# The last third of the scan output, turned by VectorE in four pieces instead of by TensorE

**Profiler page.** One profiled execution on the slowest core, in us unless ns is written; L12 is line 12 of the kernel. 1 busy time (PEld: TensorE's weight loads), 2 busy tenths in 40 slices (PEclk: granted clock), 3 DMA queues, 4 the chain that ended last, 5 costly groups with the idle time before them and its releaser, 6 DMA issues.

```text
span 795.2 us, 9708 instructions
## 1 busy us (share of the span) xinstructions
PE 790.5 (99%) x3728; PEld 657.3 (83%) x3728; DVE 619.1 (78%) x940; ACT 434.7 (55%) x516; POOL 65.9 (8%) x94
## 2 busy tenths in 40 slices
PE   9999999999999999999999999999999999999998
PEld 5988888888888888888888888888888888888886
DVE  4698899887758788888978878768667778888862
ACT  5677774476437354454337676666653735445430
POOL 4010032310000000000000000114330000000000
PEclk9999999999999999999999999999999999999999
DMA  7854456533546665665546545443445566565551
GB/s 247 291 165 158 159 199 218 193 132 121 183 144 196 205 199 176 207 196 177 209 159 211 171 148 168 149 159 108 156 156 162 166 205 194 182 208 193 180 209 53
DMA packets 85453, 141.38 MB, mean 178 GB/s; under 512 B 3438, under 2 KB 50960, under 8 KB 85408
## 3 DMA queue, kind: packets, MB, share of 16 engines
q1 hardware_dynamic: 84416, 139.73, 52.7%
q10 hardware_dynamic: 608, 0.93, 0.3%
q0 software_dynamic: 384, 0.11, 0.1%
HBM read 139.68 MB, written 1.07 MB: 177 GB/s over the span
## 4 chain that ended last, share of the span: by engine, by line
PE 99%; DMA 0%; DVE 0%; DVEq 0%; issue 0%
PE acc L1378 29%; PE acc L1380 29%; PE acc L1379 29%; PE bank L1375 4%; PE acc L1600 1%; PE bank L1500 1%; PE bank L1545 1%; PE bank L1528 1%; PE bank L1573 1%; PE bank L1551 1%; PE bank L1563 1%; DMA xr<-in_x 0%; PE bank L1574 0%; PE bank L1552 0%; PE bank L1510 0%; PE bank L1506 0%
## 5 line engine op out<-in xcount | busy, mean ns | idle before, releaser
L1026 DVE TENSOR_TENSOR lo<-raw,hi 128x2048 fp32r<-128x2048 f32 (+2 forms) x129 | 291.5, 2266 | 62.1 <-ACT hi L695 60.9
L695 ACT ACTIVATE hi<-raw 128x2048 fp32r<-128x2048 f32 (+2 forms) x129 | 241.4, 1880 | 83.4 <-DMA raw<-in_ffn_w_gate_up 41.6
L1378 PE MATMUL acc<-lo,aT_hi 128*128 128x512 f32 (+1 forms) x660 | 257.6, 390 | 0.0
L1380 PE MATMUL acc<-hi,aT_lo 128*128 128x512 f32 (+1 forms) x660 | 253.9, 385 | 0.0
L1379 PE MATMUL acc<-hi,aT_hi 128*128 128x512 f32 (+1 forms) x660 | 253.5, 384 | 0.0
L1380 PEld LDWEIGHTS acc<-hi,aT_lo 128*128 128x128 f32 x660 | 123.9, 188 | 25.1
L1379 PEld LDWEIGHTS acc<-hi,aT_hi 128*128 128x128 f32 x660 | 124.0, 188 | 24.1 <-issue 0.2
L1378 PEld LDWEIGHTS acc<-lo,aT_hi 128*128 128x128 f32 x660 | 124.0, 188 | 24.1 <-issue 0.2
L1245 DVE STREAM_TRANSPOSE uT<-un 32x256 f32<-32x256 f32 (+1 forms) x192 | 79.4, 414 | 3.1
L1378 PE MATMUL acc<-lo,uT_hi 128*128 128x512 f32 x176 | 68.6, 390 | 0.0
L1380 PE MATMUL acc<-hi,uT_lo 128*128 128x512 f32 x176 | 68.5, 389 | 0.0
(11 more groups left out here) (217 smaller groups left out, 863.8 us busy)
## 6 DMA issues: line engine op xcount, KB each, us to landing
raw<-in_ffn_w_gate_up SPq DMA_DIRECT2D x88, 512.0 KB, 4.5
raw<-in_ffn_w_down SPq DMA_DIRECT2D x22, 1024.0 KB, 4.7
raw<-in_sb_w_in SPq DMA_DIRECT2D x20, 1024.0 KB, 4.9
raw<-in_ssd_w_in SPq DMA_DIRECT2D x14, 1024.0 KB, 5.1
raw<-in_mem_w_kv SPq DMA_DIRECT2D x8, 1024.0 KB, 5.0
raw<-in_ssd_w_out SPq DMA_DIRECT2D x8, 1024.0 KB, 4.8
raw<-in_sb_w_out SPq DMA_DIRECT2D x8, 1024.0 KB, 4.7
seg<-cs_rows SPq DMA_DIRECT2D x6, 384.0 KB, 5.1
```

The lines of the kernel that those rows point to most:

```text
L695: return nc.scalar.activation(out_, in_, func, **k)
L1026: v.tensor_tensor(lo[w % RING][:, c], raw[w % RING][:, c], hi[w % RING][:, c].bitcast(F), ALU.subtract).then_inc(lo_ready, 1)
L1378: mm(ps, stat_hi, mov_lo, start=first, stop=False)
L1380: return mm(ps, stat_lo, mov_hi, start=False, stop=last)
```

**Old kernel.**

| | before |
|---|---|
| time, median of 3 runs | 796.65 us |
| profiled execution | 797.15 us |
| its span | 795.2 us |
| TensorE busy | 790.5 us (99%) |
| VectorE busy | 619.1 us (78%) |
| ScalarE busy | 434.7 us (55%) |
| TensorE's share of the chain that ended last | 99% |
| granted TensorE clock | 1.00 |

**Computes.**

```python
def _ssd_mix(h, mem_n, w_in, conv_w, conv_b, dt_bias, a_log, d_skip, norm_g, w_out,
             mem_w_kv, mq_g, mk_g):
    ...
    y = y + d_skip.astype(jnp.float32)[:, None] * xs.astype(jnp.float32)
    y = y.reshape(b, s, SSD_INNER) * jax.nn.silu(z.astype(jnp.float32))
    gs = SSD_INNER // SSD_GROUPS
    y = _rmsnorm(y.reshape(b, s, SSD_GROUPS, gs), norm_g.reshape(SSD_GROUPS, gs))
    y = y.reshape(b, s, SSD_INNER).astype(h.dtype)
    o_mem = _memory_attention(q_mem, mem_n, mem_w_kv, mq_g, mk_g)
    return jnp.concatenate([y, o_mem], axis=-1) @ w_out

def reference(...):
    ...
        x = x + mix
        x = x + _swiglu(_rmsnorm(x, ffn_norm_g[i]), ffn_w_gate_up[i], ffn_w_down[i])
```

**Modification.**

`yT` 4 and 5 go. In their place VectorE turns tiles 8 to 11 of `y` in four pieces (`yq`), each of four transposes of 32x32 squares that write 32 partitions of the buffer `nat[0]`: three with unit 31, ahead of the low part of `yT` 3, and one with unit 32. ScalarE scales the four turned tiles into `oT_hi0` with unit 32 (`yh`), VectorE makes their `oT_lo0` with unit 33 (`yl`), and TensorE waits for that before the rows 8 and 10. A later user of `nat[0]` waits too.

```diff
@@ -172,7 +172,9 @@
     for b in range(4):
         at(U_DOWN0 + 5 + b, ("kq", b))
     at(U_DOWN0 + 9, ("kg",))
-    at(31, *[("yT", j) for j in range(3, 6)])
+    at(31, ("yq", 0), ("yq", 1), ("yq", 2), ("yT", 3))
+    at(32, ("yq", 3), ("yh",))
+    at(33, ("yl",))
     input_transposes(U_FFN0 - 1, 1)
     for l, u in ((0, U_FFN0), (1, U_FFN1)):
         for p in range(FFN_PAIRS):
@@ -207,7 +209,7 @@
 
 
 
-NO_BANK = ("ksq", "kq", "kg", "gate", "silu", "seg", "segm", "pn", "dt", "memsq", "memnorm", "sps", "zd", "hn", "hr", "hm", "tq", "ts")
+NO_BANK = ("yq", "yh", "yl", "ksq", "kq", "kg", "gate", "silu", "seg", "segm", "pn", "dt", "memsq", "memnorm", "sps", "zd", "hn", "hr", "hm", "tq", "ts")
 
 EARLY, MIDDLE = ("seg", "pn", "zd", "sps", "hn"), ("segm",)
 USES = {s: i for i, s in enumerate(s for u in sorted(PLAN) for s in PLAN[u] if s[0] not in NO_BANK)}
@@ -744,6 +746,7 @@
                     act.wait_ge(S("rstd"), 2)
                 if name == "qm1":
                     act.wait_ge(S("rstd"), 4)
+                    act.wait_ge(S("y_late"), 1)
                 if name in NAT_ORDER and NAT_ORDER.index(name) >= 2:
                     user = NAT[NAT_ORDER[NAT_ORDER.index(name) - 2]]
                     if user:
@@ -900,6 +903,12 @@
                         last = f(oT_hi0[:, 2 * j + q, :], T(step)[:, q * SEQ:(q + 1) * SEQ],
                                  scale=vcol[:, NORM_G + 2 * j + q:NORM_G + 2 * j + q + 1])
                     last.then_inc(S("yT_hi"), 1)
+                elif kind == "yh":
+                    act.wait_ge(S("y_turned"), 4)
+                    for j in range(4):
+                        last = f(oT_hi0[:, 8 + j, :], nat[0][:, j // 2, j % 2 * SEQ:(j % 2 + 1) * SEQ],
+                                 scale=vcol[:, NORM_G + 8 + j:NORM_G + 9 + j])
+                    last.then_inc(S("y_late_hi"), 1)
                 elif kind == "sc":
                     _, l, hp, t = step
                     i = SC_ORDER.index((l, hp, t))
@@ -1204,6 +1213,25 @@
                                                       vcol[:, g:g + 1], oT_hi0[:, 2 * j + q, :].bitcast(F),
                                                       ALU.mult, ALU.subtract)
                     read(step, last)
+                elif kind == "yq":
+                    b = step[1]
+                    if b == 0:
+                        dve.wait_ge(S("y_normed"), 2 * TOK)
+                        for h in range(2):
+                            wait_full(dve, ("hT", "km0", h))
+                    rows = y[:, :, D:D + 4 * P].rearrange("p t (j n) -> p t j n", n=P)
+                    cols_ = nat[0][:].rearrange("p a (b t n) -> p t (a b) n", b=2, n=P)
+                    for a in range(4):
+                        last = v.transpose(cols_[32 * b:32 * b + 32, :, :, 32 * a:32 * a + 32],
+                                           rows[32 * a:32 * a + 32, :, :, 32 * b:32 * b + 32])
+                    last.then_inc(S("y_turned"), 1)
+                elif kind == "yl":
+                    dve.wait_ge(S("y_late_hi"), 1)
+                    for j in range(4):
+                        last = v.scalar_tensor_tensor(oT_lo0[:, 8 + j, :], nat[0][:, j // 2, j % 2 * SEQ:(j % 2 + 1) * SEQ],
+                                                      vcol[:, NORM_G + 8 + j:NORM_G + 9 + j],
+                                                      oT_hi0[:, 8 + j, :].bitcast(F), ALU.mult, ALU.subtract)
+                    last.then_inc(S("y_late"), 1)
                 elif kind == "sc":
                     _, l, hp, t = step
                     i = SC_ORDER.index((l, hp, t))
@@ -1656,7 +1684,9 @@
                             steps(step)
 
             def wait_rows(step):
-                if step[0] == "gated":
+                if step[0] == "late":
+                    pe.wait_ge(S("y_late"), 1)
+                elif step[0] == "gated":
                     pe.wait_ge(S("pair_lo"), FFN_BLOCKS * step[1] + step[2] + 1)
                 else:
                     wait_read(pe, step)
@@ -1697,7 +1727,8 @@
             keep_warm(1)
             column_phase(U_IN0, A_IN0, 0, [b[2] for b in IN0], [i for i, b in enumerate(IN0) if b[0][1:2] == "m"])
             row_phase(U_OUT0, A_OUT0, 1, OUT0_ROWS,
-                      lambda kt: [("mo", 0, (kt - 12) // 2)] if kt >= 12 else [("yT", kt // 2)], oT_hi0, oT_lo0)
+                      lambda kt: [("mo", 0, (kt - 12) // 2)] if kt >= 12 else [("late",) if kt >= 8 else ("yT", kt // 2)],
+                      oT_hi0, oT_lo0)
             column_phase(U_FFN0, A_FFN0, 1, [COLS] * FFN_BLOCKS)
             row_phase(U_DOWN0, A_DOWN0, 2, DOWN_ROWS, lambda kt: [("gated", 0, kt // 2)], uT_hi, uT_lo)
             column_phase(U_IN1, A_IN1, 2, [b[2] for b in IN1])
```

**Estimate beforehand.** The prediction took TensorE, busy 99% of the span, to bound the kernel. The seventh unit starting at 230.8 instead of 227.3, with the 0.8 us of turns gone, made +3.5 us: 800.2 us, range 799.2 to 802.6.

**Outcome.** The kernel now needs 0.79% more time.

The changed kernel takes 803.08 us, the median of 5 runs (802.98 to 803.42), against 797.02 us (796.47 to 798.52) for the kernel before, run again beside it: a ratio of 1.0079, 95% interval 1.0068 to 1.0089. It is 6.1 us slower; the forecast was 3.5 us slower.

A forecast was written before the change was run, and what follows sets the result against it.

The forecast's parts named there:

- TensorE sets the end, and nothing behind gives a wait back: Whole kernel: TensorE, busy 99% of the span, bounds it and has no other waits behind the change to absorb a delay.
- the queues set the start of the seventh unit, at about 230.8: Output projection: VectorE's and ScalarE's queued work delays tiles 8 to 11, so TensorE starts there at 230.8 instead of 227.3.
- the turns are worth 0.8 us on TensorE: Behind the fourth weight unit: 8 of 12 turns leave TensorE, 0.10 us each, so 0.8 us goes.
- for this gain the low parts would have to pass the eighth unit's weights on VectorE: Faster case: chain done by 226.5, giving 795.8 us, but program order prevents it; faster by over 0.2% had chance 0.04.
- the likeliest sum is the late start alone, +3.5 us: At the seventh unit: TensorE stands still over 4 us and starts at 230.8 instead of 227.3, adding 3.5 us.
- upper side: Behind the standstill: a 4 us gap could cost TensorE its granted clock; half speed would add 1 to 3 us.
- The range, 799.2 to 802.6 us: Whole kernel: the interval given around the predicted 800.2 us; slower by over 0.2% had chance 0.90.

**Why the prediction was wrong in size and right in its chain.**

The main cause: moving the turns to VectorE makes TensorE wait 4.5 us for the low parts (`oT_lo0`) of four tiles of the scan output, because two engines hold them up in turn by the order of their queues, and during the wait TensorE's granted clock falls to half, so that the next 12 matmuls cost 2.4 us more. Together, less the 0.8 us of turns that TensorE no longer makes, that is the 6.1 us by which the time rose (797.02 to 803.08 us).

- **That TensorE sets the end, and nothing behind gives a wait back: right.** The seventh weight unit of the output projection started 3.5 us later than before, and with the 2.4 us of slow matmuls the span grew by 5.9 us, all of it kept to the end.
- **That the queues set the start of the seventh unit, at about 230.8: right.** It started at 230.81, through the steps that were forecast: 12 transposes 5.40 us, the fourth piece 1.80, the scaling 1.71, the copy and the subtraction of the eighth unit's weights, and the low parts 1.67. That it agrees to 0.01 us is luck: the chain took 0.3 us longer than forecast, from 212.97 to 230.76, and began 0.2 us earlier than the 213.2 it was counted from. That order and not the amount of work is at fault was shown on each engine: with only the low parts put ahead of the eighth unit's weights on VectorE the kernel took 796.89 us and waited 0.51 us; with only ScalarE's scaling put behind its copy of those weights it took 797.13 us and waited 0.92 us. VectorE did the same 16 transposes in both.
- **That the turns are worth 0.8 us on TensorE: right.** With the pieces, the scaling and the low parts a unit or more earlier, nothing waits, and the median is 796.13 us against 796.91 for the kernel before; the interval of the ratio, 0.9978 to 0.9996, is a gain of 0.3 to 1.8 us.
- **That for this gain the low parts would have to pass the eighth unit's weights on VectorE: not enough.** With that alone the kernel took 796.89 us and still waited 0.51 us. The gain came when the whole chain started earlier.
- **That the likeliest sum is the late start alone, +3.5 us: wrong, and this is the step that failed.** The prediction forecast a standstill of over 4 us and named the clock, at 1 to 3 us, but only as an upper side: in the sum it stood at nothing, and no reason was given. The trace before, whose longest wait of TensorE is 1.1 us, could not show the price. The runs do: the granted clock was 1.00 up to 228, 0.97 in the microsecond after, and 0.50 from 229 to 235, and 12 matmuls took 5.15 us in place of 2.73. With matmuls of ones filling the wait the clock stayed at 1.00 and the kernel took 800.52 us, 3.6 us above the kernel before: the sum as forecast. The rest, 2.6 us by these two times and 2.4 by the timeline, goes with the clock.
- **The range, 799.2 to 802.6 us, was too low** for the same reason: 796.65 + 3.5 + 2.4 is 802.6, its upper end, and the kernel before came out at 797.02 when it was run again. It was also narrower than the prediction's own upper side, as 3 us on top of 800.2 is 803.2.

The 0.43 us from start to start of matmuls of 512 columns at half clock agrees with the Trainium skill, "TensorE: Matmul & The Clock Gate", section "Wait — 56ns, not 53.3ns?", which gives 426.7 ns for a cold array. The same section gives 215.7 ns for a warm one; this kernel's traces show 0.227 us at a granted clock of 1.00, and the measurement decides.

Why one waiting step holds up work that is ready is seen in ScalarE's queue: with the scaling put behind it, the copy of the eighth unit's weights started at 219.84 us; with the scaling ahead of it, at 224.95, when the scaling was nearly through. "TensorE: Matmul & The Clock Gate" in the Trainium skill, section "Architectural detail: the array is 16× 32×32, not 1× 128×128", calls these two engines' queues strictly first in, first out; these runs agree.

**What to carry to other kernels.**

Work moved from a bound engine to an idle one is judged by when its result arrives, not by the busy share: walk the consumer's wait back through each queue, and look for a step that waits for another engine while work that is ready, or that others need first, stands behind it, here on both engines. When the walk ends in a standstill of TensorE as long as this one, put the clock's fall into the sum and not only into the range: a wait of 4.5 us cost 2.4 us more here, while waits of 0.5 and 0.9 us left the clock at 1.00; nothing between was measured. If the wait can't be avoided, matmuls that nothing reads kept the clock up here (800.52 us instead of 803.08). And where the chain has room earlier, issue it there, as with the idle time of VectorE around the unit before: that took 796.13 us.

**What was not expected of the hardware.**

How promptly the clock fell: TensorE had last worked at 226.3 us, and the granted clock was 0.97 in 228 to 229 and 0.50 in 229 to 230, so that the last 1.8 of the 4.5 us of standstill were already at the lower level. It stayed there until about 235.7, nearly 5 us into the work that followed. This is one trace, but each of the five runs shows the same mean clock, 0.996.

And how unequal the two ways of turning are here: the 16 transposes with which VectorE turns the four tiles take 7.2 us, where the 8 turns took TensorE 0.8 us.
